# The first two token tiles of a hybrid decoder step, multiplied by quarters of w_kv

**Profile.** The page is one execution under the profiler, slowest core; times in us unless marked ns, Lnnn a source line. Parts: engine busy times, 40 slices in busy tenths (PEclk is TensorE's granted clock), DMA queues, the critical chain, the costliest instruction groups (busy, mean ns, idle before and its releaser), DMA issues.

```text
span 947.4 us, 19597 instructions; the slowest of 8 cores (940.4 to 947.4 us)
## 1 busy us (share of the span) xinstructions
PE 864.5 (91%) x6993; PEld 493.1 (52%) x7058; DVE 527.4 (56%) x1373; ACT 505.1 (53%) x914; POOL 160.2 (17%) x273
## 2 busy tenths in 40 slices
PE   5689899989999899999999999967678789999999
PEld 2356555445567667767754445531344356644444
DVE  3388742268854533445533768999990999012121
ACT  2497942236549997200047664447798988700000
POOL 2046641011112111122000000000221112210000
PEclk9799999999999999999999999985899999999999
DMA  8979429955126879599643222031000000996553
GB/s 208 286 217 208 155 49 160 163 95 91 24 44 115 150 121 166 102 161 165 120 75 60 46 46 45 2 57 33 1 1 1 2 1 2 176 219 184 146 142 116
DMA packets 28735, 98.32 MB, mean 104 GB/s; under 512 B 7257, under 2 KB 9313, under 8 KB 22881
## 3 DMA queue, kind: packets, MB, share of 16 engines
q0 software_dynamic: 9792, 59.05, 36.8%
q1 hardware_dynamic: 18850, 38.02, 13.4%
HBM read 145.22 MB, written 10.81 MB: 165 GB/s over the span
## 4 chain that ended last, share of the span: by engine, by line
PE 73%; ACT 12%; DMA 7%; issue 4%; DVE 2%; POOL 1%; SPq 0%; ACTq 0%; DVEq 0%; POOLq 0%
PE psum L1053 28%; PE psum L1225 12%; PE psum L912 10%; ACT t L1822 4%; DMA t<-w_kv 3%; PE psum L962 3%; PE psum L977 3%; PE psum L880 2%; DMA t<-xall 2%; PE psum L979 2%; ACT t L1824 2%; PE psum L1016 2%; PE psum L941 2%; DMA t<-t 2%; PE psum L1124 1%
## 5 line engine op out<-in xcount | busy, mean ns | idle before, releaser
L1053 PE MATMUL psum<-t,t 128*128 128x384 bf16 (+2 forms) x1920 | 299.8, 310 | 0.1
L1053 PEld LDWEIGHTS psum<-t,t 128*128 128x128 bf16 x1920 | 179.9, 98 | 98.5 <-issue 17.0
L1822 ACT ACTIVATE t<-psum 128x1024 bf16<-128x1024 f32 x140 | 139.9, 1028 | 46.4 <-PE psum L962 30.8
L1499 DVE TENSOR_SCALAR_CACHE_REDUCE t<-t,t 128x512 bf16<-128x512 f32 (+6 forms) x98 | 151.4, 1545 | 2.9
L912 PE MATMUL psum<-t,t 128*128 128x512 bf16 x497 | 114.5, 383 | 0.8
L1225 PE MATMUL psum<-t,t 128*128 128x512 bf16 x500 | 110.2, 379 | 0.7
L1669 DVE TENSOR_TENSOR t<-psum,t 128x512 f32<-128x512 f32 (+1 forms) x36 | 22.8, 634 | 116.0 <-PE psum L1225 97.2
L1824 ACT ACTIVATE t<-psum 128x1024 bf16<-128x1024 f32 x72 | 73.6, 1024 | 20.7 <-PE psum L979 20.7
L962 PE MATMUL psum<-t,t 64*128 64x512 bf16 (+1 forms) x304 | 60.2, 403 | 22.9 <-ACT t L1822 12.6
L1225 PEld LDWEIGHTS psum<-t,t 128*128 128x128 bf16 x512 | 49.8, 98 | 59.0
L880 PE MATMUL psum<-t,t 128*128 128x512 bf16 x255 | 71.3, 393 | 7.5 <-DMA t<-w_kv 7.5
(11 more groups left out here) (213 smaller groups left out, 1132.6 us busy)
## 6 DMA issues: line engine op xcount, KB each, us to landing
t<-w_f POOLq DMA_DIRECT2D x20, 1024.0 KB, 12.4
t<-xall SPq DMA_DIRECT2D x17, 1024.0 KB, 17.1
t<-w_q POOLq DMA_DIRECT2D x4, 2048.0 KB, 17.3
t<-w_out POOLq DMA_DIRECT2D x4, 2048.0 KB, 18.8
t<-xall SPq DMA_DIRECT2D x32, 256.0 KB, 4.6
y_own<-t SPq DMA_DIRECT2D x32, 256.0 KB, 3.4
t<-w_kv POOLq DMA_DIRECT2D x4, 592.0 KB, 22.4
v_own<-t SPq DMA_DIRECT2D x8, 128.0 KB, 5.2
```

The costliest lines, as they stand in the source:

```text
L1053: ins = pe.matmul(ps[bk][:, 0:nn], lhsT=Wf[l % NF][:, kt, sub * 128:(sub + 1) * 128], rhs=xnT_own[:, kt, c0:c0 + nn], start=kt == 0, stop= ...
L1499: chain(v.tensor_scalar(out=jb[:, 0:nk], in0=IS[p][:, 0:nk], scalar1=bis[:, 6:7], scalar2=None, op0=ALU.is_ge, op1=ALU.add, accum_out=bis[ ...
L1822: ac.activation(out=Rh[ORD[i] % 5], in_=PP[i % 2], func=AF.Relu)._wait_ge(s_qk, ORD[i] + 1).then_inc(s_rl, 1)
```

**Old kernel.**

| | us |
|---|---|
| median of three runs | 955.45 |
| lowest and highest run | 953.39, 956.63 |
| the profiled execution, its time | 949.28 |
| the profiled execution, span of its slowest core | 947.4 |
| TensorE busy in that span | 864.5 (91%) |
| VectorE busy | 527.4 (56%) |
| ScalarE busy | 505.1 (53%) |

**Computes.**

```python
def rmsnorm(x, g):
    xf = x.astype(jnp.float32)
    y = xf * lax.rsqrt(jnp.mean(xf * xf, axis=-1, keepdims=True) + EPS)
    return (y * g.astype(jnp.float32)).astype(x.dtype)

def mixer_layer(x, pos, conv_buf, attn_fn, norm_in, w_in, g_q, g_k, g_kidx, w_conv, w_out):
    p = split_proj(rmsnorm(x, norm_in) @ w_in)
    ...
    k = partial_rope(rmsnorm(p["k"].reshape(Bn, T, N_KV_HEADS, HEAD_DIM), g_k), pos, ROPE_DIM)
    v = p["v"].reshape(Bn, T, N_KV_HEADS, HEAD_DIM)
    ki = partial_rope(rmsnorm(p["k_idx"], g_kidx)[:, :, None, :], pos, IDX_ROPE_DIM)[:, :, 0]
    ...
    attn = attn_fn(q, k, v, qi, ki, wi)
    ...
    return x + mix @ w_out, k, v, ki, new_buf
```

**Patch.** TensorE multiplies tiles 0 and 1 together, one quarter of w_kv after the other, with the transposes of tile 2 ahead of the last quarter and those of tile 3 behind it. ScalarE and VectorE copy out tile 1 before they turn to tile 2, and square, scale and copy out tile 2 and square and scale tile 3 ahead of the loop. In the loop tiles 4 and 5 are squared and scaled in turns 0 and 1, so for tiles 3 to 5 this comes one turn sooner than before; from turn 2 on the turn of each tile is as it was. SyncE issues the loads of x tiles 3 and 4 when the second and the third quarter of w_kv have landed, instead of when tiles 0 and 1 have been scaled.

```diff
+    def x_turn(n, ahead):
+        if n < 2:
+            return (4 + n,)
+        return [tt for tt in x_ahead(n, ahead) if tt > 5]
...
-            sp.wait_ge(s_xs, 1)
+            sp.wait_ge(d_wkv[1], 16)
             load_x(3)
-            sp.wait_ge(s_xs, 2)
+            sp.wait_ge(d_wkv[2], 16)
             load_x(4)
...
+            def kv_mm_first():
+                pe.wait_ge(s_gc, 4)
+                for j in range(4):
+                    if j == 3:
+                        x_transposes(2)
+                    pe.wait_ge(d_wkv[j], 16)
+                    for n in range(2):
+                        if j == 0:
+                            pe.wait_ge(s_pevA, n + 1)
+                            pe.wait_ge(s_pevD, n + 1)
+                        src, t0 = xn_dst(n)
+                        for kt in range(4 * j, 4 * j + 4):
+                            pe.matmul(ps[2 * n], lhsT=src[:, kt, t0:t0 + 128], rhs=Wkv[:, kt, 0:512], start=kt == 0, stop=kt == 15)
+                            ins = pe.matmul(ps[2 * n + 1][:, 0:80], lhsT=src[:, kt, t0:t0 + 128], rhs=Wkv[:, kt, 512:592],
+                                            start=kt == 0, stop=kt == 15)
+                        if j == 3:
+                            ins.then_inc(s_kmm, 1)
...
             x_transposes(0)
             x_transposes(1)
-            for n in range(17):
+            kv_mm_first()
+            x_transposes(3)
+            for n in range(2, 17):
                 kv_mm(n)
...
             x_scale(0)
             x_scale(1)
             x_evict(0)
+            x_evict(1)
             x_scale(2)
-            x_evict(1)
+            x_evict(2)
+            x_scale(3)
             v.wait_ge(d_c, 16)
             for n in range(17):
-                if n + 2 < 17:
+                if 0 < n < 15:
                     x_evict(n + 2)
                 kv_norm(n)
-                for tt in x_ahead(n, 4):
+                for tt in x_turn(n, 4):
                     x_scale(tt)
...
             x_square(0)
             x_square(1)
             x_evict(0)
+            x_evict(1)
             x_square(2)
-            x_evict(1)
+            x_evict(2)
+            x_square(3)
             for n in range(17):
                 kv_evict(n)
-                if n + 2 < 17:
+                if 0 < n < 15:
                     x_evict(n + 2)
                 if n >= 2:
                     kv_evict_T(n - 2)
-                for tt in x_ahead(n, 5):
+                for tt in x_turn(n, 5):
                     x_square(tt)
```

More of the change, by code:

```diff
@@ L869, in kv_mm @@
                 pe.wait_ge(s_pevD, n + 1)
[L870 to L876, removed]
+                pe.wait_ge(s_kv, n - 1)
+                pe.wait_ge(s_kst, n - 1)
                 for kt in range(16):
-                    if n == 0 and kt % 4 == 0:
-                        pe.wait_ge(d_wkv[kt // 4], 16)
                     pe.matmul(ps[bk], lhsT=src[:, kt, t0:t0 + 128], rhs=Wkv[:, kt, 0:512], start=kt == 0, stop=kt == 15)
@@ L1178, in _ @@
                     x_transposes(n + 2)
-                if n >= 2:
-                    kv_transposes(n - 2)
+                kv_transposes(n - 2)
             for m in range(NQ):
```

**After the run.** Faster: a run takes 0.68% less time than it did.

The changed kernel takes 947.39 us in the median of six runs (946.04 to 951.70), the kernel before about 955 us beside it (953.30 to 956.63 in the runs that are compared). The ratio is 0.9932, with a 95% interval of 0.9913 to 0.9950: 0.0068 x 955 = 6.5 us faster. The profiled execution of the changed kernel took 947.50 us, on core 3 with a span of 945.6 us. In some executions cores of one die show a lower mean granted clock (0.80 to 0.94, where the others show about 0.97) and the time is longer; these are left out of every comparison here.

What follows compares the result with a forecast made beforehand. The first stage was taken as bound in turn by w_kv's landing, the squares-to-transposes chain and x tile landings. Savings of 3.0 and 5.0 us made 8.0, limited by a later x load to 6.5: 949.0 us, between 944.0 and 954.0.

Steps and rivals of the forecast that it cites:

- Tile 1's three quarters, multiplied during the wait for w_kv: TensorE, first stage: three quarters of tile 1's 4.03 us product, moved into the 5.50 us wait, save 3.0 us.
- The sooner squares: First stage: transposes of tiles 3, 4 and 5, squared and scaled a turn sooner, find their tile ready, saving 5.0 us.
- Holding back the loads of tiles 3 and 4 costs nothing in the sum: First stage: the sum of 8.0 us set no cost against tile 3's load being held to the second quarter's landing.
- The way to a slower kernel: A late tile 3 stops ScalarE and VectorE, putting a later x tile off some 2 us: 957.5 us; slower had chance 0.06.
- A later x tile's load takes part of it: First stage: the x tile load taking 21.07 us from 73.07 us limits the 8.0 us; its landing gains 6.5 us.
- The idle share put at 0.19 x 30 = 5.7 us: DMA engines, 0.81 busy from 30 to 60 us: x buffers freed sooner pull 5.7 us of transfer into that stretch.
- The further 1 us from the neighbouring stretches: DMA time beside the 30 to 60 us stretch: perhaps 1 us more for the later x tile's landing.
- The total: First stage: quarters' 3.0 us and sooner squares' 5.0 us give 8.0 us, not all lasting; predicted time 949.0 us.
- the smaller term, that of the load: The later x tile's landing in the first stage, a gain of 6.5 us, against 8.0 us from quarters and squares.
- The stages behind pass it on: Stages after the first start from its end and should pass on its gain of 6.5 us.

**Why the prediction was right in the time and wrong in two terms.**

The prediction was 949.0 us, 6.45 us faster than 955.45; 947.39 us were measured, and 6.5 us by the ratio. The main cause is that tiles 3 to 5 are squared and scaled one turn sooner, which frees the x buffers sooner and lets the x loads into DMA time that was idle. With only this part of the change the kernel took 0.9948 of the time before (0.9924 to 0.9972), 5.0 of the 6.5 us, and reached tile 13, whose load holds the stage, at 87.95 us, as the whole change does (87.89; before 93.72). With the whole change, but the loads of tiles 8 to 10 put back to about their times of before, tile 13 fell back to 92.84 us.

- **Tile 1's three quarters, multiplied during the wait for w_kv, save 3.0 us.** This term failed: it was mis-sized. With the quarters alone nothing was saved in the first stage: tile 12 came at 85.37 us (before 84.57) and the queries began at 131.34 us (before 129.70). On top of the sooner squares, with the x loads alike, they gave 78.58 - 76.71 = 1.9 us at tile 12 and 1.1 us at tile 13. The wait was not filled: in the mean of the cores TensorE had waited 5.2 us for w_kv's last quarter, and after the change it waited 2.4 us for the scaling of tile 2 and 1.4 us for the last quarter. And with the quarters alone the turn behind it waits for the scaling of tile 3. That stands behind ScalarE's copies out of tile 0's product, which still needs the last quarter: tile 3's square began at 39.9 us, before at 39.7, and TensorE waited 10.0 us for scalings on the slowest core instead of 5.0 us. I had added two waits of one engine that follow each other, and shortening the first lengthened the second.
- **The sooner squares save 5.0 us.** Right, and somewhat low: with them alone tile 12 came 84.57 - 78.58 = 6.0 us sooner, in the mean of the cores.
- **Holding back the loads of tiles 3 and 4 costs nothing in the sum.** This failed by about 1 us in the traces: with the two loads issued as before and all else as changed, tile 12 came 78.11 - 76.71 = 1.4 us sooner and tile 13 1.1 us. The way to a slower kernel was that a late tile 3 stops ScalarE and VectorE: ScalarE waited 0.2 to 0.9 us for it over the cores, so the mechanism is there and small. The ratio of 0.9924 without the held loads does not tell it from 0.9932.
- **A later x tile's load takes part of it, and lands about 6.5 us sooner.** Right in kind. The idle share put at 0.19 x 30 = 5.7 us was filled: from 35 to 60 us the DMA share rose from 0.76 to 0.985, (0.985 - 0.76) x 25 = 5.6 us, and tile 13's square came 93.72 - 87.89 = 5.8 us sooner. The further 1 us from the neighbouring stretches, for which the prediction had no row, did not show. When the loads of tiles 8 to 10 were put back to about their times of before, all else as changed, the share was 0.80 and the ratio 0.9968; tile 13's own load was issued as soon as after the change (66.54 and 67.10 us, before 73.55), and tile 13 came at 92.84 us all the same. When the load of w_q, the weight of the query projections, was moved out of the way instead, tile 13's wait vanished (82.50 us) and the ratio was 0.9872. That load is issued by GpSimd and the x tiles by SyncE, yet one holds up the other, by 87.89 - 82.50 = 5.4 us for tile 13. The Trainium skill, page "DMA: Bandwidth & Descriptors", section "Issuing engines are not separate DMA queues", says that transfers started by different engines run on the same 16 DMA engines and interleave. These runs agree.
- **The total.** At tile 12 the terms, added in this order, measured 6.0 + 1.9 - 1.4 = 6.5 us where the prediction had 5.0 + 3.0 = 8.0. The predicted time was taken from the smaller term, that of the load, so these errors did not reach it. That 6.45 and 6.5 us meet so closely is luck: the load's term is 5.8 us in the traces, and the interval of the timed gain is 4.8 to 8.3 us.
- **The stages behind pass it on.** In the timed runs the gain is there at the end: 6.5 us. In the two profiled executions the lead is 129.70 - 124.80 = 4.9 us at the queries and 2.9 us when the gate and convolution projections begin, and from there to the output projection both take 562 us. The loss between is told below; as the profiled execution of before was a quick one, it is not a loss that the change is shown to cause.

What stays open: with the loads of tiles 8 to 10 held back 3.1 us of the gain remain in the timed runs, and the traces do not show from where. The stage of the query projections, whose length differs by some us between executions (told below), is a candidate, not a shown cause.

**What to carry to other kernels.**

Before adding up waits, ask of each what the engine would meet next if it were gone: of two waits of one engine in a row, filling the sooner one is worth little while the later one hangs on another engine's list. Here it gave nothing alone and 1.9 us at tile 12 once the later one was shortened too. Where a stage is held by loads, count the idle share of the DMA engines ahead of the late load; here 5.6 us of filled idle time gave 5.8 us. A large load that is needed only later, and is issued in the middle of such a stage, is worth moving: a turn index of 8 instead of 4 gave 5.4 us at tile 13.

**What the runs showed of the hardware.**

A short wait in the query projections cost a changing amount, because its length differed and because TensorE's granted clock fell after it on some cores and not on others. TensorE waits there for VectorE, which waits for small transfers that fill a tile of queries (8.19 us on core 3 after the change). The busy time from 185 to 200 us, granted clock third from the end, after the change on core 3, where TensorE's wait was 3.3 us:

```profile
185.00:200.00 15.00, 11.75 (x135) 6.20 (x133) 7.26 (x23) 4.65 (x11) 0.54 (x1) 0.77 0.23 37
```

The granted clock is 0.77 in the mean of the stretch, so between the levels of 1.2 and 2.4 GHz, and the 16 query products behind the wait took 6.36 us. On core 3 of the kernel before the same wait of 3.3 us left the clock at 1.00, and 16 such products took 3.61 us. Over eight cores the clock of this stretch is 0.986 in the profiled execution of before, 0.904 after the change, and 0.815 in the kernel before with w_q later; the wait is 1.9, 2.8 and 3.7 us in the mean, and the time from the first query product to the gate projections is 132.6, 134.6 and 136.5 us. A stage that the change does not touch thus differs by some us between these executions, which is why the size of the whole gain is not taken from single profiled executions. The Trainium skill, page "TensorE: Matmul & The Clock Gate", section "Part 1: The HAM clock gate", says that a gate halves the clock by how busy the engine has been recently. A clock that falls after a wait agrees with it. The two cores with equal waits show that the length of the wait alone did not decide it here.
